# Transposes of keys, convolution history and cached state moved among the handovers between sublayers

**Trace summary.** How to read it: one execution, slowest core, us unless ns; L and a number is a source line. 1 busy time by engine, 2 the same in 40 slices (tenths; PEclk the granted TensorE clock), 3 DMA queues, 4 the chain that set the end, 5 groups by cost and what they waited for, 6 DMA issues and landing times.

```text
span 1254.5 us, 24574 instructions
## 1 busy us (share of the span) xinstructions
PE 1229.0 (98%) x9557; PEld 1172.0 (93%) x9557; DVE 806.7 (64%) x1462; ACT 597.7 (48%) x988; POOL 145.5 (12%) x77
## 2 busy tenths in 40 slices
PE   5999999999999999999999999999999999999997
PEld 4999999989959999999999999998896799999997
DVE  5676654679766876664486665447995577766543
ACT  3554444444357654444354444435534675444442
POOL 5000000046530000000000000003555000000000
PEclk9999999999999999999999999999999999999998
DMA  6355554445722355445435555454375044545451
GB/s 192 124 179 167 163 175 160 135 159 160 203 87 68 124 185 183 153 162 163 159 104 185 180 167 179 152 169 163 107 207 167 2 154 139 194 149 172 155 168 38
DMA packets 186102, 189.84 MB, mean 151 GB/s; under 512 B 9348, under 2 KB 181644, under 8 KB 186030
## 3 DMA queue, kind: packets, MB, share of 16 engines
q1 hardware_dynamic: 185230, 188.20, 47.2%
q0 software_dynamic: 416, 0.51, 0.2%
q10 hardware_dynamic: 384, 0.13, 0.0%
HBM read 179.21 MB, written 3.93 MB: 146 GB/s over the span
## 4 chain that ended last, share of the span: by engine, by line
PE 87%; DVE 8%; ACT 2%; issue 2%; DMA 1%; DVEq 0%; SPq 0%; ACTq 0%
PE ps L1246 24%; PE ps L1247 23%; PE ps L1248 23%; PE ps L1531 3%; PE ps L1321 2%; PE ps L1322 2%; PE ps L1325 2%; DVE score L991 2%; DVE m L989 2%; ACT whi L443 1%; PE ps L1402 1%; DMA raw<-in_ffn_w_up 1%; PE ps L1297 1%; DVE wlo L789 1%; PE ps L1702 1%
## 5 line engine op out<-in xcount | busy, mean ns | idle before, releaser
L789 DVE TENSOR_TENSOR wlo<-raw,whi 128x1024 fp32r<-128x1024 f32 (+1 forms) x285 | 339.8, 1194 | 295.7 <-ACT whi L443 292.7
L1246 PE MATMUL ps<-hh,wlo 128*128 128x288 f32 x1744 | 521.7, 299 | 0.7 <-DVE wdiag L1028 0.4
L1247 PE MATMUL ps<-hl,whi 128*128 128x288 f32 x1744 | 514.4, 295 | 0.0
L1248 PE MATMUL ps<-hh,whi 128*128 128x288 f32 x1744 | 512.9, 294 | 0.0
L443 ACT ACTIVATE whi<-raw 128x1024 fp32r<-128x1024 f32 (+1 forms) x336 | 346.1, 1035 | 291.1 <-PE ps L1248 239.8
L1246 PEld LDWEIGHTS ps<-hh,wlo 128*128 128x128 f32 x1744 | 326.8, 187 | 4.0 <-POOL wlo L1195 1.2
L1247 PEld LDWEIGHTS ps<-hl,whi 128*128 128x128 f32 x1744 | 327.4, 188 | 1.2
L1248 PEld LDWEIGHTS ps<-hh,whi 128*128 128x128 f32 x1744 | 328.3, 188 | 0.0
L1246 PE MATMUL ps<-ghi,wlo 128*128 128x288 f32 x704 | 208.4, 296 | 0.0
L1247 PE MATMUL ps<-glo,whi 128*128 128x288 f32 x704 | 207.7, 295 | 0.0
L1248 PE MATMUL ps<-ghi,whi 128*128 128x288 f32 x704 | 207.0, 294 | 0.0
(11 more groups left out here) (207 smaller groups left out, 1081.7 us busy)
## 6 DMA issues: line engine op xcount, KB each, us to landing
raw<-in_ffn_w_up SPq DMA_DIRECT2D x88, 1024.0 KB, 5.1
raw<-in_ffn_w_down SPq DMA_DIRECT2D x32, 1024.0 KB, 5.0
raw<-in_w_in SPq DMA_DIRECT2D x24, 1024.0 KB, 5.3
raw<-in_ffn_w_down SPq DMA_DIRECT2D x16, 768.0 KB, 4.2
raw<-in_w_out SPq DMA_DIRECT2D x8, 1024.0 KB, 5.5
rep<-ext SPq DMA_DIRECT2D x64, 86.5 KB, 3.7
kc<-in_cache_k SPq DMA_DIRECT2D x2, 1024.0 KB, 8.5
vc<-in_cache_v SPq DMA_DIRECT2D x2, 1024.0 KB, 10.5
```

Of the source, the lines that this page charges most:

```text
L789: dve.tensor_tensor(wlo[:, split_slot, 0:n, :], raw[:, raw_slot, 0:n, cols], whi[:, split_slot, 0:n, :].bitcast(F32), ALU.subtract).then_i ...
L1246: pe.matmul(out, wlo[:, slot, k, :], hi, start=start, stop=False)
L1247: pe.matmul(out, whi[:, slot, k, :], lo, start=False, stop=False)
L1248: return pe.matmul(out, whi[:, slot, k, :], hi, start=False, stop=stop)
```

**Old kernel.**

| what | before |
|---|---|
| time, median of 3 runs | 1255.67 us (1254.13 to 1258.48) |
| the profiled execution's span | 1254.5 us |
| TensorE matmuls busy | 1229.0 us (98%) |
| VectorE busy | 806.7 us (64%) |
| ScalarE busy | 597.7 us (48%) |
| mean granted TensorE clock | 0.994 |
| TensorE's share of the chain that ended last | 87% |
| filler matmuls (L1297), records, busy | 72, 11.6 us |

**Reference program.**

```python
def half_step_ffn(x, g_pre, g_post, w_up, w_down):
    h = rms_norm(x, g_pre) @ w_up
    gate, up = h[..., :D_FF], h[..., D_FF:]
    y = (jax.nn.silu(gate) * up) @ w_down
    return x + 0.5 * rms_norm(y, g_post)

def encoder_layer(x, pos, past, lw):
    x = half_step_ffn(x, ...ffn1...)
    h = rms_norm(x, lw['mix_norm_pre'])
    m, new_state = hybrid_mixer(h, pos, past, ...)   # conv group and top-k attention group
    x = x + rms_norm(m, lw['mix_norm_post'])
    x = half_step_ffn(x, ...ffn2...)
    return x, new_state
```

**Change tried.** Four of the twelve key transposes stay ahead of the broadcast after the mixer, and eight go behind it. The history matmuls (eight for each layer) move from the handover after the mixer to the one after the second FFN, with their copies to `crow` and their stores. The four transposes of the cached convolution state move from the middle of the mixer to the handover after the first FFN. Fillers remain only after the first FFN, five in place of six, and write bank 4.

```diff
...
 GROUPS = CC // QUAD
 SPAN = CO + 4 * (TQ - 1)
 SPAN0 = (0, P, T - P)
-KEEP_BUSY = 6
+KEEP_BUSY = 5
 MERGED = 5
 PROJ_BANK = (0, 0, 0, 4, 0, 4)
 INDEX_BANKS = (2, 3, 7, 6)
 PARTS = (8, 8, 6)
+HISTORY_BANK = (2, 7)
 QI, A, G, Q, K, V = 0, 4, 8, 12, 16, 20
...
                 load(0, u + 4 * i - 2, strip_view("w_in", m, 0, D, c0))
                 load(1, u + 4 * i, strip_view("w_in", m, 0, D, c0 + STRIP))
+            def save_history(m):
+                sp.wait_ge(crow_ready, 2 * m + 2)
+                sp.dma_start(prompt_conv[m, 0], crow[:, 0, :]).then_inc(late_out, 16)
+                sp.dma_start(sample_conv[m, 0], crow[:, 1, :]).then_inc(late_out, 16)
+
             def replicate(b):
                 for j in range(4):
...
                     sp.dma_start(raw[:, 1], strip_view("ffn1_w_up", 0, 0, D, DFF)).then_inc(loaded[1], 16)
                 else:
                     up_step(f, 0)
+                if f:
+                    up_step(f, 1)
+                if f == 2:
+                    save_history(0)
                 if f % 2:
                     m = f // 2
-                    up_step(f, 1)
-                    sp.wait_ge(crow_ready, 2 * m + 2)
                     sp.wait_ge(krow_ready, 3 * m + 3)
-                    sp.dma_start(prompt_conv[m, 0], crow[:, 0, :]).then_inc(late_out, 16)
-                    sp.dma_start(sample_conv[m, 0], crow[:, 1, :]).then_inc(late_out, 16)
                     sp.dma_start(prompt_k[m, 0].rearrange("(j p) h d -> p j (h d)", p=P), krow[:, 0:2, :]).then_inc(late_out, 16)
                     sp.dma_start(sample_k[m, 0].rearrange("p h d -> p (h d)"), krow[0:DEC, 2, :]).then_inc(late_out, 16)
-                with sp.Fori(2 if f % 2 else 1, UP_STEPS) as i:
+                with sp.Fori(2 if f else 1, UP_STEPS) as i:
                     up_step(f, i)
                 if f % 2 == 0:
                     m = f // 2
...
                     sp.dma_start(sample_v[m, 0].rearrange("p h d -> p (h d)"), vrow[0:DEC, 2, :]).then_inc(rows_out, 16)
                     sp.dma_start(prompt_ki[m, 0].rearrange("(j p) d -> p j d", p=P), kirow[:, 0:2, :]).then_inc(rows_out, 16)
                     sp.dma_start(sample_ki[m, 0], kirow[0:DEC, 2, :]).then_inc(rows_out, 16)
+            save_history(DEPTH - 1)
             for half in range(2):
                 cols = slice(half * 512, (half + 1) * 512)
                 for tt, (t0, n) in enumerate(TOK):
...
                 if c == 3:
                     act.wait_ge(krow_T, 3 * m + 3)
                     act.activation(krow[0:DEC, 2, :], bank(2, slice(64, 64 + DEC), n=CC), ACT.Copy).then_inc(krow_ready, 1)
+
+            def save_history(m, c):
+
                 if c in (4, 5):
                     g = c - 4
                     act.wait_ge(crow_T, 2 * m + g + 1)
-                    act.activation(crow[:, g, :], bank(2, slice(32 * g, 32 * g + HIST), n=CC), ACT.Copy).then_inc(crow_ready, 1)
+                    act.activation(crow[:, g, :], bank(HISTORY_BANK[m], slice(32 * g, 32 * g + HIST), n=CC),
+                                   ACT.Copy).then_inc(crow_ready, 1)
             def save_cached(m, c):
...
                 act.wait_ge(tail_done, m + 1)
                 act.activation(wiT[HD:WIDX, :], bank(4, slice(HD, WIDX)), ACT.Copy).then_inc(tail_saved, 1)
                 split_next(QI)
+                act.wait_ge(st_T, m + 1)
+                act.activation(ext[:, :, HIST + SEQ:HIST + SEQ + HIST],
+                               bank(5, n=CT * HIST).rearrange("p (c t) -> p c t", c=CT), ACT.Copy).then_inc(st_ready, 1)
                 split_next(QI + 1)
                 pre_root(s)
                 split_next(QI + 2)
...
                     save_proj(k, k - A)
                     split_next(k)
-                act.wait_ge(st_T, m + 1)
-                act.activation(ext[:, :, HIST + SEQ:HIST + SEQ + HIST],
-                               bank(4, n=CT * HIST).rearrange("p (c t) -> p c t", c=CT), ACT.Copy).then_inc(st_ready, 1)
                 for n, hp in enumerate((1, 2, 3, 0)):
                     act.wait_ge(kcT_done, 4 * m + n + 1)
                     act.activation(kTs[:, hp, 0:PAST], bank(4 + hp, n=PAST), ACT.Copy).then_inc(kTs_ready, 1)
...
             act.activation(tap4[:], bank(1, n=DEPTH * GROUPS * TQ), ACT.Copy).then_inc(par_ready, 1)
             for l in range(DEPTH):
                 if l:
-                    split_x(3 * l, 4 * l, gain(0, l, 0))
+                    split_x(3 * l, 4 * l, gain(0, l, 0), between=lambda c: save_history(l - 1, c))
                 ffn(2 * l, 3 * l)
                 split_x(3 * l + 1, 4 * l + 1, gain(2, l, 0), between=lambda c: save_cached(l, c))
                 mixer(l, 3 * l + 1)
                 split_x(3 * l + 2, 4 * l + 3, gain(4, l, 0), between=lambda c: save_rows(l, c))
                 act.wait_ge(rows_out, 16 * 4 * (l + 1))
                 ffn(2 * l + 1, 3 * l + 2)
+            for c in (4, 5):
+                save_history(DEPTH - 1, c)
             for n in range(6):
                 half, tt = divmod(n, 3)
                 act.wait_ge(yT_done, n + 1)
...
                 pe.wait_ge(accx_ready, s + 1)
                 pe.matmul(bank(6), ones[:], accx[:], start=True, stop=True).then_inc(sx_done, 1)
+            def turn_keys(tt):
+
+                t0, n = TOK[tt]
+                for c in range(4):
+                    o = (K + c) * T + t0
+                    if tt < 2:
+                        last = pe.transpose(bank(tt, slice(0, n), c * P, P), proj[:, o:o + n], ident[:])
+                    else:
+                        last = pe.matmul(bank(2, slice(64, 64 + n), c * P, P), proj[:, o:o + n], ident[:],
+                                         start=True, stop=True)
+                last.then_inc(krow_T, 1)
+
             def sum_y(s, cached=None, rows=None):
...
                 if rows is not None:
                     pe.wait_ge(y_saved, 8 * s + 7)
-                    for tt, (t0, n) in enumerate(TOK):
-                        for c in range(4):
-                            o = (K + c) * T + t0
-                            if tt < 2:
-                                last = pe.transpose(bank(tt, slice(0, n), c * P, P), proj[:, o:o + n], ident[:])
-                            else:
-                                last = pe.matmul(bank(2, slice(64, 64 + n), c * P, P), proj[:, o:o + n], ident[:],
-                                                 start=True, stop=True)
-                        last.then_inc(krow_T, 1)
+                    turn_keys(0)
                 pe.wait_ge(rcol_ready, s + 1)
                 for j, (t0, n) in enumerate(TOK):
                     last = pe.matmul(bank(6, lo=8 + t0, n=n), rcol[:, j:j + 1].to_broadcast([P, P]),
...
                 if rows is not None:
+                    turn_keys(1)
+                    turn_keys(2)
+                if s % 3 == 2:
+                    m = s // 3
+                    pe.wait_ge(y_saved, 8 * s + 7)
                     for g, c0 in enumerate((SEQ, EXT - HIST)):
                         for ct in range(CT):
-                            last = pe.matmul(bank(2, slice(32 * g, 32 * g + HIST), ct * P, P), ext[:, ct, c0:c0 + HIST], ident[:],
-                                             start=True, stop=True)
+                            last = pe.matmul(bank(HISTORY_BANK[m], slice(32 * g, 32 * g + HIST), ct * P, P),
+                                             ext[:, ct, c0:c0 + HIST], ident[:], start=True, stop=True)
                         last.then_inc(crow_T, 1)
                 if cached is not None:
                     pe.wait_ge(kidx_in, 32 * (cached + 1))
                     for j in range(4):
                         last = pe.transpose(bank(7, n=P, lo=P * j), kidx[:, j, :], ident[:])
                     last.then_inc(kidx_T, 1)
-                for _ in range(KEEP_BUSY):
-                    pe.matmul(bank(5, n=P), ones[:], ident[:], start=True, stop=True)
+                    pe.wait_ge(state_in, 16 * (cached + 1))
+                    for ct in range(CT):
+                        last = pe.transpose(bank(5, lo=HIST * ct, n=HIST), statein[:, ct * P:(ct + 1) * P],
+                                            ident[0:HIST, 0:HIST])
+                    last.then_inc(st_T, 1)
+                for _ in range(KEEP_BUSY if s % 3 == 0 else 0):
+                    pe.matmul(bank(4, n=P), ones[:], ident[:], start=True, stop=True)
             def tail(k):
...
                 u = ffn_unit(f)
                 for rel in range(4):
                     if second and f % 2 and rel < 3:
-                        if rel < 2:
-                            pe.wait_ge(krow_ready, 3 * (f // 2) + rel + 1)
-                        else:
-                            pe.wait_ge(crow_ready, 2 * (f // 2) + 2)
+                        pe.wait_ge(krow_ready, 3 * (f // 2) + rel + 1)
+                    if second and f == 2 and rel == 2:
+                        pe.wait_ge(crow_ready, 2)
```

(8 more changed lines are left out.)

**Estimate beforehand.** TensorE, 98% busy, was taken as the bound. Gains of 2.0 us for two mixers, less 0.2 for the state and 0.4 for the clock, add up to 1.4 us; the forecast was 1254.0 us, likeliest 1251.0 to 1257.5.

**Effect.** About level: a run takes 0.44% more time than it did.

The changed kernel is slower: its time is 1.0044 times that of the kernel before, with a 95% interval of 1.0030 to 1.0058, some 5.5 us. Ten executions gave a median of 1263.2 us (1258.4 to 1264.64), those of the kernel before beside them 1256.76 us (1254.13 to 1258.48). The traced execution is the shortest of the ten, 1258.4 us with a span of 1256.6 us, so the trace holds less of the loss than the median does.

The account below looks back on a forecast made before the run.

Parts of the forecast that it names:

- the 0.4 us that they leave in the mixer: Mixer: the time freed by moving the state transposes out, 0.4 us, lies under VectorE's top-k chain and was counted as nothing.
- The mixer handover's mechanism: Handover after each mixer: earlier broadcast and no fillers start the first step 1.4 us earlier, 1.0 us kept per mixer.
- the clock's part: Mixer handover: TensorE would now idle 1.1 us where it had none, and the clock takes back 0.4 us.
- The state's new place: Handover after the first FFN: four small state transposes replace one filler, at about 0.1 us more each.
- history in the fillers' place after the second FFN: Handover after the second FFN: history matmuls replace fillers at about equal length, counted as nothing.
- history's last copies and stores at the end: Near the kernel's end: these lie in ScalarE's idle time, counted as nothing.
- The way to slower that was named: Clock falls after both mixers, longer ones at other handovers: 1 us each, about 1260 us; slower by over 0.3%: chance 0.11.

**Why the prediction was wrong.**

The main cause: the move of the cached state's transposes out of the mixer made VectorE wait for GpSimd in the second mixer. With 0.43 us less on TensorE, GpSimd's 2.4 us split of the next weights (into their low part wlo) started 0.19 us before VectorE's masking of score, the instruction that turns the top-k's scores into a mask, and no longer 0.30 us after it, and the masking took 2.41 us and not 0.35 us. Moved alone, the state made the kernel before 1.0038 times as slow (1.0027 to 1.0050, some 4.8 us), where the whole change took 1.0044. Either filling the gap with unread transposes (1.0008) or moving the one masking instruction to a later place (1.0002) brought the changed kernel back to the time before.

The Trainium skill, "SBUF — State Buffer", section "Who interferes with whom", says that VectorE's copies and tensor-scalar operations in their two-port mode share a port pair with GpSimd, and that the one that issues second is blocked until the other's instruction ends. The traces agree: the masking started at 915.80, GpSimd's split ran from 915.61 to 918.00, and the masking ended at 918.21. In the other order, 0.30 us apart, it took 0.35 us. That the masking runs in that mode, and that the port pair is what it waits for, no run here measures; the runs show the order and the durations.

- **The step that failed**: the prediction said of the state's transposes that "the 0.4 us that they leave in the mixer lie under VectorE's top-k chain", and counted that as nothing. It is true that TensorE there waits for VectorE, so less work on TensorE gains nothing. But TensorE also sets when slots of whi (the weights' high part, which GpSimd's split reads) come free: ScalarE's wait for TensorE ahead of that whi fell from 1.84 to 1.44 us, GpSimd followed ScalarE, and so it held up the very chain that TensorE waits for. The margin was 0.30 us, and 0.43 us were taken out.
- **What it cost, step by step.** Compare the traced execution of the change with that of its version with the state's transposes back in the mixer; in both the second mixer's first step ran at full clock (2.98 and 2.91 us after rcol, the reciprocal root at which a handover's broadcast starts). From that first matmul to the first rotary partner product, the matmul that reads VectorE's ropb, it is 68.27 us against 66.22 us: 2.05 us, as much as the masking grew (2.06 us). From there to the mixer's closing sum it is 103.35 us against 100.81 us: another 2.54 us. TensorE's clock fell at its idle stretch of 2.86 us and stayed at 1.2 GHz for some 6.7 us in the traced execution, against none with the state back. In the three other traces with the collision the granted clock was 0.89 over 916 to 932 us, some 3.5 us at 1.2 GHz, and this second stretch took 102.04 to 102.07 us: the low clock's share varies. In the first mixer the split that mattered was itself queued behind an earlier one, started 0.12 us after the masking, and nothing was lost: from the first step to the closing sum 167.1 us, 167.2 before.
- **The mixer handover's mechanism was right, the clock's part was likely too small.** Four key transposes ahead of the broadcast and eight behind it were to let the first step start 1.4 us earlier. At full clock it did: 2.91 us after rcol against 4.26 us. But of ten such handovers in the five traces without fillers there, four ran at a low clock, with 3.38 to 4.40 us; of the four in the kernel before and in the one where only the state moved, none. The clock's part was sized at 0.4 us in all; the four late starts, spread over the ten handovers, are 0.38 us a handover, an estimate of some 0.75 us for two mixers. Keys, history and fillers changed without the state came to 0.9996 (0.9985 to 1.0008), some 0.5 us gained where 1.6 us were forecast (2.0 less 0.4); the interval doesn't tell these two apart. (The prediction's terms add up to 1.4 us gained, 2.0 less 0.2 and 0.4; its 1254.0 us is a gain of 1.7 us.)
- **The state's new place was also priced too low.** The four state transposes and five fillers after the first FFN were to cost 0.1 us more than six fillers. At full clock they did: the first step came 2.98 us after rcol, against 2.91 or 2.92 us. But in the six traces with them there the clock fell at eight of twelve such handovers, and the first step came after 4.03 to 5.27 us; with the old six fillers and no state it fell at one of four, with 3.46 us. With so few executions, how often each falls isn't settled.
- **What was rightly counted as nothing**: history in the fillers' place after the second FFN (first step 3.09 us after rcol, 3.48 before, both at a low clock; 2.92 to 4.05 us in the five traces with history alone there), and history's last copies and stores at the end (from the last rcol to the end 13.4 us, 14.3 before).
- **The way to slower that was named** was a fall of the clock at handovers without fillers. It isn't the main cause: with the fillers back at all handovers the kernel was no faster (1.0062), and without them, but with the masking moved, it was level with the kernel before (1.0002).
- **Open**: the median is some 5 us above the traced execution. The mean granted clock over the ten executions goes from 0.993 in the shortest to 0.988 in the longest, which fits some 13 us more at the low clock (an estimate, 2 x 0.005 x 1260), but no trace of a long execution shows where. One place is likely, not shown: the handovers after the first FFN just named. Where the state's gap was filled by unread transposes, the one traced execution was among the longest (1261.54 us of 1255.86 to 1261.59) and had both of them at the low clock, some 2.2 us late each.

**What to carry to other kernels.**

Before work is taken off an engine with slack, look at who runs on its clock: if it paces a GpSimd operation of 2.4 us, and a short VectorE operation on the critical chain starts a few tenths of a microsecond ahead of that, the order of the two can be worth more than the work. In the trace, compare one instruction's shortest and longest duration: 0.35 against 2.41 us for the same form was the sign here that it waited inside. Cheap cures are to move the instruction out of the chain or to keep the two engines from meeting; filler work of equal length shows the cause fast.

**What was not expected of the hardware.**

- An instruction that waits for the other engine shows as busy: VectorE's 2.41 us count as work, and the list of waits names VectorE, not GpSimd, as the cause of TensorE's 2.86 us.
- Fillers after a handover don't hold the clock reliably. Six of them, behind an idle stretch of 0.78 us, took 1.50, 2.91 and 2.41 us at three handovers in the same trace of the kernel before, and with fillers back at all handovers the clock still fell after both first FFNs (0.60 over 8 us at the first). Without them the clock fell at four of ten mixer handovers, and the first step then came 0.5 to 1.5 us later than at full clock.
- More instructions made the kernel faster: four unread transposes for each mixer took the changed kernel from 1.0044 to 1.0008 times the time before.
